# Layered decoder step on eight cores: another order and other fetches in the first recurrent stage, and squares of four chunks added on VectorE before the norm sums

## What was changed

In `pre_norm`, everywhere but in the two norms that lead group 0 into its RG-LRU stage, VectorE adds the squares of chunks 2 and 3 to those of 0 and 1, then chunk 1 to chunk 0, and the ones products go over chunks 0, 4, 5, 6 and 7. `fold` and `norm_rstd`, which it calls, are as before.

In the first RG-LRU stage the weights no longer wait for all four parts of the first tile, but for the second one; the second tile is loaded behind the sixth weight slot and not the fifth, and its norm is put after block 1 and not block 0; two pairs of slots change places in the order; the output weights are fetched twice, once for each tile, the first time behind the second tile's load; the first block's TensorE work is cut into three pieces, and the conv and the cast behind it are marked urgent in group 0. The second tile of the short-conv stage follows 7 units behind the first and not 8, and a seeded offset of 0 to 12 is added to the priorities in most stages (`shift` is called at the head of each unit).

```diff
--- before.py
+++ after.py
@@ -45,22 +45,29 @@
 W_DN1 = 85
 W_ALL = 96
 JF = 8
-X_GATE = 3
-SKEW = 8
+JA = 4
+X_GATE = 5
+O_GATE = 1
+W_GATED = 1
+SKEW = 7
 PRE_FOLD = 0
+PRE_HALF = 1
+STRONG = 0
+XCB_URGENT = 1
+CONV_URGENT = 1
 GP_U = 0
 GP_G = 0
 GP_X = 0
 GP_S = 0
 GG0 = (0, 4, 44, 54, 22, 44, 54, 22)
 RB0 = (10, 64, 76, 32, 64, 76, 32, 64)
-PN1 = 0
+PN1 = 1
 PRE_TO = 4
 BIAS_R = -100000
 CELL = 178
 NCELL = 88
 LAZY = type(lambda: 0)
-R_FIRST = [0, 1, 8, 2, 3, 4, 5, 9, 6, 7]
+R_FIRST = [0, 1, 8, 2, 4, 3, 9, 6, 5, 7]
 R_AT = {2: [0, 1, 8], 6: [2, 3], 10: [4, 5, 9], 14: [6, 7]}

 class Sched:
@@ -163,9 +170,9 @@
 DMA_BOTH = 60e3
 DMA_LAT = 2.0
 TABLE_US = 1.28
-TABLE_HOLD = 4.0
-SEED = 1
-SPREAD = 0
+TABLE_HOLD = 4
+SEEDS = (35706, 0, 92589, 47900, 55177, 52910, 12583, 91806, 0, 29864, 80477, 69553, 8782, 38840, 55961, 6222)
+SPREAD = 12
 F_SILU, F_GELU, F_TANH, F_EXP, F_LN = {18}, {11}, {0, 11, 18}, {0, 6}, {6}

 
@@ -228,17 +235,21 @@
         self.res = {}
         self.bias = 0
         self.urgent = False
-        self.rnd = SEED
-        self.off = 0
+        self.strong = 0
+        self.rnd, self.on, self.off = 0, False, 0
+
+    def stage(self, i):
+        self.rnd, self.on = SEEDS[i], SEEDS[i] > 0

     def shift(self):

         self.rnd = (self.rnd * 1103515245 + 12345) % 2147483648
-        self.off = (self.rnd >> 8) % (SPREAD + 1)
+        self.off = (self.rnd >> 8) % (SPREAD + 1) if self.on else 0

     def add(self, eng, parts, us, fam=None, dsem=None, nbytes=0, touch=(), after=()):
         n = Node(len(self.nodes), eng, parts, us, fam, len(self.nodes) + self.off + (self.bias if eng == "pe" else 0), dsem, nbytes)
         n.urgent = self.urgent
+        n.strong = self.strong
         reads = dict.fromkeys(k for p in parts for k in p[1])
         writes = dict.fromkeys(k for p in parts for k in p[2])
         preds = {}
@@ -318,7 +329,7 @@
                     load = n.fam is not None and fams is not None and not (n.fam & fams)
                     if load and s - n.ready > TABLE_HOLD:
                         load = False
-                    return (load, not n.urgent, all(b.pool.name != "PS" for b in n.bufs), n.prio)
+                    return (-n.strong, load, not n.urgent, all(b.pool.name != "PS" for b in n.bufs), n.prio)
                 s, n = min((x for x in found if x[0] <= first + 0.1), key=rank)
                 best = (first, s, n)
             assert best is not None, [(e, len(cand[e]), [(c.idx, c.parts[0][2]) for c in cand[e][:4]]) for e in ENGS]
@@ -556,9 +567,12 @@
                 reads=XK(n, w * h // 2, (w * h + w) // 2))

         def fetch_all():
-            fetch(0, R_FIRST, (0, XK(0)))
+            fetch(0, R_FIRST, (0, XK(0)[W_GATED:W_GATED + 1]))
+            load_x(0, 1, [slots[(0, R_FIRST[X_GATE])][0]()])
+            fetch(0, range(W_RGO, W_FF0), (0, XK(1)) if O_GATE else None)
+            fetch(0, range(W_FF0, W_FF0 + JA))
             fetch(0, range(W_RGO, W_FF0))
-            fetch(0, range(W_FF0, W_FF0 + JF))
+            fetch(0, range(W_FF0 + JA, W_FF0 + JF))
             for g in range(NGRP):
                 fetch(g, range(W_FF0, W_FF1))
                 for j in range(FC):
@@ -572,7 +586,6 @@
         load_x(0, 0, (), 4)
         DMA("sp", lambda: DS_P, PST[:, :, :], pst[:, :, :], 471040, writes=["PST"])
         fetch_all()
-        load_x(0, 1, [slots[(0, X_GATE)][0]()])
         OP("dve", "memset", ONES[:, :], 1.0, us=0.2, writes=["ONES"])
         OP("dve", "memset", HST[:, :], 0.0, us=0.1, writes=[("HST", b) for b in range(4)])
         OP("dve", "memset", HSAV[:, :, :, :], 0.0, us=0.1, writes=[("HSAV", 0), ("HSAV", 1)])
@@ -621,7 +634,11 @@
             w = KC // parts
             for c in range(0, KC, w):
                 ACTF(lambda c=c: SQ[:, q.i + c // 4, c % 4:c % 4 + w, 0:sz], lambda c=c: xv(c, w), AF.Square, w * sz, xk(c, w), [q(i / 2) for i in range(c // 2, (c + w) // 2)])
-            if PRE_FOLD > (g == 0 and mixer and layer == 0):
+            if PRE_HALF and (g or not mixer or layer):
+                fold(q, 0, 2, 2, sz)
+                fold(q, 0, 1, 1, sz)
+                R, rk = norm_rstd(q, sz, (0, 4, 5, 6, 7))
+            elif PRE_FOLD > (g == 0 and mixer and layer == 0):
                 fold(q, 0, 4, 4, sz)
                 if PRE_TO == 2:
                     fold(q, 0, 2, 2, sz)
@@ -657,7 +674,7 @@
             P.shift()
             sq = buf("SQ", 2)
             for m in range(KC):
-                b, h = buf("PS", 1, 4), m // 4
+                b, h = buf("PS"), m // 4
                 pairs = []
                 for k in range(nk):
                     wv, key = lhs(k, m)
@@ -689,7 +706,7 @@
             sz = TILES[g * NTILE + n][1]

             def lhs(k, m):
-                wv, key = wslot(g, base + m // 2, KC, 256)
+                wv, key = wslot(g, base + m // 2, KC, 256, n if g == 0 and base == W_RGO else -1)
                 return wv(k, (m % 2) * 128, (m % 2) * 128 + 128), key
             out_proj(g, n, lambda k: ("G", k, n), KC, lhs, lambda k: G[:, n, k, 0:sz], post_row, None, early)

@@ -717,10 +734,11 @@
                 front.append((bank(bg, sz, j), bg(j), sz,
                               [(wg(k, j * 128, j * 128 + 128), HN[:, hn, k, HALO:HALO + sz], [kg, ("HN", hn, k)]) for k in range(KC)]))
             if unit == 0:
-                MM(front, after=cells(F["XC"], 4) + cells(F["GG"], 4), turn=True)
-            else:
-                for i, grp in enumerate(front):
+                MM(front[:2], after=cells(F["XC"], 4), turn=True)
+            for i, grp in enumerate(front):
+                if unit or i > 1:
                     MM([grp], after=cf("XC" if i < 2 else "GG", F, i % 2))
+            P.urgent = g < CONV_URGENT
             for j in range(2):
                 c = 2 * blk + j
                 xk, pk = cf("XC", F, j), [bx(j)]
@@ -740,11 +758,13 @@
                     for k in range(3):
                         STT(xcs, XRS[:, :, k:k + ST], pcol(c, R_RGCW + k), xcs, ALU.mult, ALU.add, NSC, sk + xk + PK, xk)
                     COPY(OST[:, c, O_RGC_S:O_RGC_S + 48].rearrange("p (s t) -> p s t", t=3), XRS[:, :, 4:7], sk, [("OST", c)])
+            P.urgent = g < XCB_URGENT
             if GP_X and g == 0:
                 OP("pool", "tensor_scalar", XCB[:, :, 0:sz], XC[:, :, 0:sz], 1.0, 0.0, reads=cells(F["XC"], 4), writes=cells(F["XCB"], 2),
-                   us=0.1 + 0.8e-3 * 2 * sz, op0=ALU.mult, op1=ALU.add)
+                   us=0.1 + 1.3e-3 * 2 * sz, op0=ALU.mult, op1=ALU.add)
             else:
                 ACTF(XCB[:, :, 0:sz], XC[:, :, 0:sz], AF.Copy, 2 * sz, cells(F["XC"], 4), cells(F["XCB"], 2))
+            P.urgent = False
             ACTF(GG[:, :, 0:sz], lambda: PS[:, bg.i:bg.i + 2, 0:sz], AF.Gelu_apprx_tanh, 2 * sz, [bg(0), bg(1)], cells(F["GG"], 4))
             wv, key = wslot(g, W_GATE + blk // 2, 8, 256, copy)
             for t, dst, dn in ((0, RR, "RR"), (1, IG, "IG")):
@@ -860,23 +880,33 @@
         pre_norm(0, 0, R_NORM, 0, True, parts=4)
         prepare()
         unit = 0
+        P.stage(0)
         for n in range(NTILE):
             for blk in range(4):
+                P.strong = STRONG if n == 0 else 0
                 rg_block(0, n, blk, unit)
+                P.strong = 0
                 unit += 1
                 if n == 0 and blk == PN1:
+                    P.strong = STRONG
                     pre_norm(0, 1, R_NORM, 0, True, calm=True)
+                    P.strong = 0
+            P.strong = STRONG if n == 0 else 0
             mixer_out(0, n, W_RGO, R_NORM + 2)
             pre_norm(0, n, R_NORM + 4, 0, False)
+            P.strong = 0
         P.bias = 100000
         for j in range(JF):
             ffn_unit(0, 0, j, W_FF0, 0)
         P.bias = 0
         for g in range(NGRP):
+            P.stage(1 + 5 * g)
             for j in range(FC):
                 for n in range(1 if g == 0 and j < JF else 0, NTILE):
                     ffn_unit(g, n, j, W_FF0, -1)
+            P.stage(2 + 5 * g)
             ffn_down(g, 0, W_DN0)
+            P.stage(3 + 5 * g)
             k = 0
             for i in range(KC + SKEW):
                 for n, c in ((0, i), (1, i - SKEW)):
@@ -886,6 +916,7 @@
                         if c == KC - 1:
                             mixer_out(g, n, W_SCO, R_NORM + 3)
                             pre_norm(g, n, R_NORM + 5, 1, False)
+            P.stage(4 + 5 * g)
             for j in range(FC):
                 for n in range(NTILE):
                     ffn_unit(g, n, j, W_FF1, -1)
@@ -898,6 +929,7 @@
                         rg_block(g + 1, n, blk, unit)
                         unit += 1
                 P.bias = 0
+            P.stage(5 + 5 * g)
             ffn_down(g, 1, W_DN1)
         DMA("sp", lambda: DS_O, ostout[:, :, :], OST[:, :, :], 417792, reads=[("OST", c) for c in range(KC)])
         P.emit(S)
```

## The program it belongs to

```python
def run_trunk(x, ...):               # x: (B, T, 1024); 2 layers, mixers RG-LRU then short conv
    for i in range(2):
        hn = _rmsnorm(x, norm_mix_pre[i])            # x * rsqrt(mean(x*x) + eps) * w
        m = _rglru_block(hn, ...) if i == 0 else _shortconv_block(hn, ...)
        x = x + _rmsnorm(m, norm_mix_post[i])
        f = _swiglu(_rmsnorm(x, norm_ffn_pre[i]), wg, wu, wd)   # d_ff = 2816
        x = x + _rmsnorm(f, norm_ffn_post[i])
# RG-LRU block: z = x @ w_in; causal conv of width 4 on one half; two gates by block-diagonal
# 256x256 products and sigmoids; a = exp(-8 r softplus(-lambda)); h = a h + sqrt(1-a^2) (i * xc);
# y = (h * gelu(other half)) @ w_out
```

## Where the time went without the edit

| | us |
|---|---|
| time, median of 3 runs (lowest to highest) | 1549.9 (1549.56 to 1550.56) |
| the profiled execution's own time | 1551.47 |
| its span, slowest core (all cores 1537.9 to 1549.9) | 1549.9 |
| TensorE busy (matmul) | 1471.6 |
| VectorE busy | 759.6 |
| ScalarE busy | 769.7 |
| GpSimd busy | 156.7 |

### Its profile

The page is one execution under the profiler, slowest core; times in us unless marked ns, Lnnn a source line. Parts: engine busy times, 40 slices in busy tenths (PEclk is TensorE's granted clock), DMA queues, the critical chain, the costliest instruction groups (busy, mean ns, idle before and its releaser), DMA issues.

```text
span 1549.9 us, 23717 instructions; the slowest of 8 cores (1537.9 to 1549.9 us)
## 1 busy us (share of the span) xinstructions
PE 1471.6 (95%) x9480; PEld 928.5 (60%) x9480; DVE 759.6 (49%) x1322; ACT 769.7 (50%) x1279; POOL 156.7 (10%) x300
## 2 busy tenths in 40 slices
PE   5587899999899999999999999999999999999996
PEld 2344566666566666666666656666666666666664
DVE  4676421376578632632137667872462226664213
ACT  3887312434679854631244578885551133453122
POOL 1001110101011100111010101100101100011100
PEclk9788999999999999999999999999999999999998
DMA  9666696446966675959372779654869826485901
GB/s 173 116 97 102 106 170 113 71 80 109 185 108 124 101 142 116 191 80 172 59 122 57 141 140 155 116 97 98 173 138 145 142 45 119 76 147 83 175 8 76
DMA packets 47630, 180.88 MB, mean 117 GB/s; under 512 B 5280, under 2 KB 5280, under 8 KB 47008
## 3 DMA queue, kind: packets, MB, share of 16 engines
q0 software_dynamic: 42624, 155.21, 60.2%
q1 hardware_dynamic: 4896, 24.16, 4.6%
HBM read 325.39 MB, written 9.14 MB: 216 GB/s over the span
## 4 chain that ended last, share of the span: by engine, by line
PE 85%; DMA 7%; DVE 3%; ACT 3%; issue 1%; POOL 0%; SPq 0%; POOLq 0%; DVEq 0%
PE PS L516 85%; DMA WR<-wts 6%; DVE AR L472 2%; ACT AR L472 2%; DVE HNT L472 1%; ACT L472 1%; ACT SQ L472 1%; DMA X<-xin 0%; POOL WR L477 0%; DVE G L472 0%; DVE X L472 0%; DVE Y L472 0%; ACT RSTD L472 0%; ACT Y L472 0%; SPq L477 0%
## 5 line engine op out<-in xcount | busy, mean ns | idle before, releaser
L516 PE MATMUL PS<-HNT,WR 128*128 128x355 bf16 (+4 forms) x6144 | 965.0, 317 | 28.1 <-DMA WR<-wts 22.4
L516 PEld LDWEIGHTS PS<-HNT,WR 128*128 128x128 bf16 x6144 | 603.5, 98 | 378.3 <-DMA WR<-wts 27.9
L516 PE MATMUL PS<-AR,WR 128*128 128x355 bf16 (+1 forms) x2304 | 360.6, 315 | 18.8 <-ACT AR L472 18.8
L516 PEld LDWEIGHTS PS<-AR,WR 128*128 128x128 bf16 x2304 | 223.4, 97 | 147.8 <-ACT AR L472 20.1
L477 POOL DMA_DIRECT2D WR<-wts x296 | 156.5, 533 | 1312.7 <-PE PS L516 1298.3
L472 DVE TENSOR_TENSOR AR<-SIL,PS 128x355 bf16<-128x355 f32 (+1 forms) x264 | 135.3, 523 | 313.8 <-PE PS L516 289.5
L472 ACT ACTIVATE SIL<-PS 128x355 f32<-128x355 f32 (+1 forms) x264 | 120.4, 466 | 316.9 <-PE PS L516 308.6
L472 ACT ACTIVATE Y<-PS,PST 128x355 f32<-128x355 f32 (+1 forms) x192 | 106.8, 556 | 256.4 <-PE PS L516 256.4
L472 ACT ACT_TABLE_LOAD x122 | 156.5, 1283 | 3.2 <-PEq L398 1.1
L472 DVE TENSOR_TENSOR Y<-Y,RSTD 128x1420 f32<-128x1420 f32 (+2 forms) x50 | 78.5, 1574 | 101.2 <-ACT RSTD L472 101.2
L472 DVE TENSOR_TENSOR SQ<-SQ 128x710 bf16<-128x710 bf16 (+3 forms) x72 | 33.8, 469 | 187.5 <-ACT SQ L472 186.6
(11 more groups left out here) (46 smaller groups left out, 434.1 us busy)
## 6 DMA issues: line engine op xcount, KB each, us to landing
WR<-wts POOLq DMA_DIRECT2D x296, 512.0 KB, 9.5
yout<-X SPq DMA_DIRECT2D x10, 710.0 KB, 10.4
Y<-xin SPq DMA_DIRECT2D x8, 710.0 KB, 10.9
HNT<-xin SPq DMA_DIRECT2D x4, 1420.0 KB, 11.8
X<-xin SPq DMA_DIRECT2D x4, 355.0 KB, 5.2
X<-xin SPq DMA_DIRECT2D x2, 710.0 KB, 13.4
yout<-X SPq DMA_DIRECT2D x4, 355.0 KB, 2.3
PST<-pst SPq DMA_DIRECT2D x1, 460.0 KB, 7.8
```

The source lines that it names most:

```text
L516: return e.matmul(out(), now(lhsT), now(rhs), start=a, stop=z)
```

## On the chip

New time over old: 0.9943, so faster.

| | before | after |
|---|---|---|
| time, median us | 1549.90 | 1542.26 |
| ratio to before, 95% interval | | 0.9943 (0.993 to 0.9955) |
| profiled execution, us | 1551.47 | 1541.33 |
| its span, slowest core | 1549.9 | 1539.8 |
| its span, mean of 8 cores | 1543.8 | 1534.2 |

The kernel became faster, by 7.6 us in the medians where the forecast was 19. The ratio leaves out the slow runs, in which a group of cores ran at a lowered clock; its interval stands for a gain of 7 to 11 us.

What follows compares the result with a forecast made beforehand. The prediction took TensorE to bound the kernel behind the first stage, and chains of waits to bound the first stage. It summed 1549.9 - 9.1 (products) - 10 (waits) = 1531 us, range 1516 to 1544.

Steps and rivals of the forecast that it cites:

- 60 products times 0.152 us, 9.1 us, go where TensorE sets the end: Behind the first stage: 60 ones products vanish from the norms at one matmul step of 0.152 us each, gaining 9.1 us.
- I take nothing off for the additions, they should pass while ScalarE squares: VectorE's two additions per norm, 19 us in all, hide while ScalarE squares the second half; cost to the end: nothing.
- gaps from a shifted order: Shifted order of units opens as many gaps as the products close; part of the 1556 us case, slower given 0.06.
- the way to a slower end: Output weights and later second tile starve TensorE 12 us more in first stage, plus order gaps: 1556 us; slower 0.06.
- A fifth of the 50.8 us of waits in the first stage, about 10 us: TensorE's waits up to 190 us for casts, weights and squares total 50.8 us; the reordering gains about 10 us.
- The range and the direction: Whole kernel: 1531 us expected, 1516 to 1544; faster given 0.88, within 0.2% 0.06, slower 0.06.

## Afterwards

### Why the forecast of the gain was more than twice too high

What was measured: 1549.9 to 1542.3 us. By the trace, as a mean of the 8 cores, 6.9 us were gained up to the first down projection of the first FFN, where 10 were forecast, and 2.8 us behind it, where 9.1 were forecast.

**Why it is faster, the main cause.** Two things save work or waiting, and a third keeps them. The reordered first stage brings TensorE to the first down projection at 249.2 us where it was 256.0, and it does so with or without the additions and with or without the later offsets (249.1 to 250.1 in three more kernels). The additions of squares on VectorE remove 60 products behind that point. But neither part alone was worth much to the end: the first stage alone took 1548.5 us where the kernel before took 1550.2, the additions alone took 1553.6 where before took 1551.0, and both together without the seeded offsets behind the first stage took 1548.2 where before took 1551.0. With the offsets the ratio goes from 0.9988 to 0.9943, some 7 us; the same offsets without the additions gave 1553.0, ratio 1.0014. The offsets are thus of no worth in themselves: they pick an order that suits this one combination. In the stretch behind the first down projection (1287.7 us before; mean of 8 cores, one execution each):

| with the new first stage, us | no late offsets | with them |
|---|---|---|
| eight products | 1294.2 | 1296.7 |
| additions in place of three | 1292.1 | 1285.0 |

One line of the diff was not tested by itself: `out_proj` may now take any of the eight PSUM buffers, and not the last four alone (`buf("PS")`). It reaches every stage, gives another order when it is put into the kernel before by itself, and is in all kernels with the new first stage, so it may be part of the 6.9 us, and of the 4 to 9 us by which three of these four kernels lie above 1287.7.

**"60 products times 0.152 us, 9.1 us, go where TensorE sets the end": right in the count, wrong in what reaches the end.** The products did vanish (264 ones products to 198, 60 of the 66 behind the first stage) at about that step, 0.152 us. Behind the first down projection the mean core gained 2.8 us. Its waits grew from 10.3 to 14.4 us, and what a lowered clock costs (half of the time at 1.2 GHz, up to 1500 us, in which TensorE does not wait) from 0.6 to 2.8 us: 9.1 - 4.1 - 2.3 = 2.7. Here is how a wait costs twice, on the core of the 4.46 us wait for weights before 388.44 us (columns: stretch, its length, busy time and instructions of PE, PEld, DVE, ACT and POOL, granted clock, DMA share, GB/s):

```profile
380.00:390.00 10.00, 5.54 (x31) 3.20 (x32) 6.79 (x14) 4.09 (x5) 0.44 (x1) 0.91 1.02 193
390.00:400.00 10.00, 10.00 (x62) 6.17 (x61) 1.06 (x2) 5.09 (x12) 1.07 (x2) 0.92 1.05 173
```

After the wait the clock is at 1.2 GHz for a while, and 0.09 + 0.08 of 10 us each, 1.7 us, are lost beside it. The second stretch has TensorE busy throughout and still gets 62 matmuls done, where a stretch of 10 us at full clock has 68. The Trainium skill, "TensorE: Matmul & The Clock Gate", section "What's actually happening", says that the gate knows half and full rate only and that activity opens it; the records of this trace hold these two levels alone, and the shares between them are mixtures within a stretch.

**"I take nothing off for the additions, they should pass while ScalarE squares": the step that failed.** With nothing taken off, 9.1 us stood in the sum where 2.8 came out. It was argued from VectorE's mean, busy 129 of 240 us, and a mean hides the stretch that counts. Where the short-conv stage hands over to the FFN, VectorE was already full before the change (its slowest core's trace):

```profile
380.00:390.00 10.00, 9.48 (x60) 5.64 (x59) 9.83 (x20) 3.81 (x9) 1.58 (x3) 1.00 1.01 212
```

The two additions stand in VectorE's queue ahead of the normalized tiles that TensorE takes next. With every other instruction left in its old order, the additions in place of the products made the kernel only 3 us faster (1547.3 where before took 1550.2); TensorE waited 18 times for normalized tiles in the slowest core and not 8, and at the three hand-overs from the short-conv stage to the FFN, one in each group, the mean core lost 0.8 to 1.6 us where it should have gained 0.46. This is shown by that run. It shows a second loss too: at two norms TensorE already waited 1.8 us for ScalarE's last squares, and the three products taken away there had only filled the time.

In the changed kernel, whose order is another, the new waits lie where the second tile of the short-conv stage hands over, in groups 0 and 1:

```profile
418.51 0.96 DVE L483 TENSOR_TENSOR AR<-SIL,PS 128x355 bf16<-128x355 f32 x2
419.10 0.93 PE L527 MATMUL PS<-SQ,ONES 128*128 128x355 bf16 x5 [0.86 <-DVE AR L483]
...
419.46 0.91 DVE L483 TENSOR_TENSOR SQ<-SQ 128x710 bf16<-128x710 bf16 x2
...
420.29 0.95 DVE L483 TENSOR_TENSOR AR<-SIL,PS 128x355 bf16<-128x355 f32 x2
420.95 2.62 PE L527 MATMUL PS<-HNT,WR 128*128 128x358 bf16 x16 [0.93 <-DVE AR L483]
```

A pair of additions (SQ) runs directly ahead of the AR tiles for which TensorE waits at 420.95 us. Behind the first down projection such waits for AR tiles stand in all five kernels with the additions (1.5 to 4.0 us in the mean core, 2.6 in the changed one) and in none of the three without. That the additions alone set their length is not shown, since the order differs too.

**What the forecast left out: the order is itself an output of the change.** The planner takes new durations and answers with another order. With the additions alone it put one more FFN unit ahead of the short-conv output products, whose weights came 4.22 us late on the slowest core, and placed a norm of group 2 with no other product left to cover it, 1.72 us of waiting and a clock of 0.73 in that stretch of 10 us. Order free, the additions cost 3 us; order held, they gained 3: the order alone was worth about 6 us, not much less than the whole change. The forecast named gaps from a shifted order only as the way to a slower end; it gave the offsets no term in the sum.

**"A fifth of the 50.8 us of waits in the first stage, about 10 us": the right kind, sized 3 us too large.** The waits up to the first down projection fell by 7.4 us (53.4 to 46.1, mean core) and the time by 6.9. The waits for casts did go, from 19.7 to 4.9 us in the slowest cores, but 10.1 us of waits for normalized tiles came: 4.1 at the first tile (in the other seven cores that wait is still for weights), 2.2 at the second tile, whose norm comes later, and 3.8 at the norm ahead of the FFN, which waits as long without the additions. The weights' own wait did not shrink, 17.3 to 18.1 us. The chain of waits shows why (start, duration, what), before:

```profile
14.20 31.90 DMA WR<-wts
```

and after:

```profile
11.47 32.87 DMA WR<-wts
```

It starts 2.7 us earlier and takes 1 us more: the stretch up to about 45 us is as long as its transfers in both orders (DMA share 0.92 before, 0.98 after, from 0 to 40 us). The urgent marks on the conv and the cast were not what removed the waits for casts: without them these stay at 6.3 us, while the first down projection comes 3.6 us later.

**The range and the direction** held: faster was right, and 1542.3 lies at the upper end of 1516 to 1544. What stays open is which of the fetch order, the later norm, the cut first block and the freer choice of PSUM buffers carries the other 3 us of the first stage; they were not taken apart.

### What to carry to other kernels

Work taken off a busy engine is worth its time only where that engine does not stand for something else soon after; read the short stretch where a stage hands over, and there the busy share of the engine that the work is moved to, not the mean of the kernel. Where a planner or a compiler makes the order, a change of a few durations moves the time by the planner's new order as well: hold the order in one experiment to see what the change is worth by itself. Seeds or offsets that were chosen with one version belong to that version, and have to be chosen anew after each change.

### What the runs showed of the hardware

A wait of TensorE of 2 to 5 us was often, but not always, followed by a time at 1.2 GHz. In the kernel with the additions alone the slowest core waits 4.22 us and then works at half the clock; 17 matmuls get done in 4.72 us, in which 31 would fit at 0.152 us each:

```profile
395.28:400.00 4.72, 4.72 (x17) 2.40 (x18) 0.00 (x0) 0.47 (x1) 0.00 (x0) 0.50 1.06 166
```

In the changed kernel, where the slowest core waits 4.46 us for weights, another waits 2.28 us for the same weights, and its granted clock stays at 1.00. So one program did not cost the same on every core: the eight cores lost 1.4 to 4.1 us to the clock behind the first down projection in the changed kernel, and 0 to 3.0 before.

A short wait costs more than the timeline lists: where TensorE waits 0.17 us ahead of each product, the products of 355 columns follow at 0.50 us and not at 0.152.
